# A 1-core hybrid decoder step: the stages of two token mixers laid at other k-tiles between the projection's matmuls

### What does this kernel compute?

```python
h = rmsnorm(x, norm1_w)
proj = h @ w_in                      # 2048 -> 8 GDN heads (q,k,v,z) and 8 HGRN2 heads (q,f,i,z), 128 wide each
# GDN, per head and chunk: A + I = strict lower(k_b k^T * decay) + I;  sol = solve(A + I, [v_b | k_b e^b])
#   v_new = U - W S;  o = (q e^b) S + (q k^T * decay) v_new;  S = e^bl S + (k e^(bl-b))^T v_new
# HGRN2, per head and chunk: f = lb + (1-lb) sigmoid(f);  b = cumsum(log f);  k = 1 - f
#   A[t,s] = sum_k q k exp(b_t - b_s);  o = (q e^b) S + A v;  S = e^bl S + (k e^(bl-b))^T v
og = gated_head_norm(o_gdn, z_gdn);  oh = gated_head_norm(o_hg, z_hg)
x = x + concat(og, oh) @ w_out
x = x + relu(rmsnorm(x, norm2_w) @ w_up)**2 @ w_down
return rmsnorm(x, final_w), states
```

### Which lines change?

GDN's chain is spread over k-tiles 25 to 52 of its half instead of 25 to 63; its closing norm (`out`) moves from k-tile 2 of the next half to 56, and HGRN2's forget gate (`gates`) from k-tile 3 of the next half to 60 of the same half. The sigmoid of HGRN2's z moves from `gates` to `gates_b` and `turn_v`. HGRN2's early stages move to k-tiles 2 to 14, and its levels and end from 24 to 58 to 16 to 57. For the last head, the splits of the first three k-tiles of the output projection are put behind the forget gate inside the last unit, the loads of GDN's outputs begin one unit earlier, k-tile 7 (the last GDN head) becomes the fifth in order, and the other splits and the fill steps are dealt out anew.

```diff
-K_ORDER = [7] + list(range(7)) + list(range(8, KT))
+K_ORDER = [0, 1, 2, 3, 7, 4, 5, 6] + list(range(8, KT))
-SPLITS = {"gdn_out": (0,), "gates": (1,), "gates_b": (2,), "turn_k": (3,), "stw": (4, 5), "diag": (6,), "l1": (7,), "l4": (8,),
-          "l8": (9,), "l16": (10,), "l32": (11,), "l64": (12,), "o": (13, 14), "out": (15,)}
+LATE_SPLITS = {"l2": (8,), "l4": (9,), "l8": (10,), "l16": (11,), "l32": (12,), "l64": (13,), "o": (14,), "out": (15,)}
+SPLITS_HI = {"gates_b": (3, 4), "turn_v": (5, 6), "turn_k": (7,), **LATE_SPLITS}
+SPLITS_LO = {"gates_b": (3, 4), "turn_v": (5,), "turn_k": (6,), "stw": (7,), **LATE_SPLITS}
-EARLY_AT = {"l2": 0, "l4": 1, "l16": 2, "l64": 3, "o": 4, "out": 5}
-FILL_TO = {"turn_v": 3, "turn_k": 4, "diag": 7, "l1": 12, "l2": 17, "l4": 22, "l8": 26, "l16": 30, "l32": 34, "l64": 39, "o": 45,
-           "out": 54, "st0": 71}
+EARLY_AT = {"l1": 0, "l2": 1, "l8": 2, "l32": 3, "o": 4, "out": 5}
+FILL_TO = {"gates_b": 3, "turn_v": 5, "turn_k": 6, "diag": 12, "l1": 16, "l2": 21, "l4": 26, "l8": 30, "l16": 34, "l32": 38, "l64": 43,
+           "o": 49, "out": 58, "st0": 71}
...
 GDN_STAGES = {"gates": 0, "norms": 14, "rows": 15, "scores": 20, "turn_v": 21, "turn_k": 22, "ws0": 23, "turn_r0": 24,
               **spread(["t1"] + T_STEPS + ["p64", "tp64", "vn0", "st0"]
-                       + [f"{s}_{c}" for c in range(1, NW) for s in ("ws", "vn", "st")], 25, 63)}
-HG_STAGES = {"gdn_out": 2, "gates": 3, "conv_in": 6, "gates_b": 9, "turn_v": 10, "turn_k": 18, "stw": 20, "diag": 22,
-             **spread([f"l{b}" for b in LEVELS] + ["o", "out", "st0"], 24, 58)}
+                       + [f"{s}_{c}" for c in range(1, NW) for s in ("ws", "vn", "st")], 25, 52),
+              "out": 56, "hg_gates": 60}
+HG_STAGES = {"gates_b": 2, "conv_in": 4, "turn_v": 6, "turn_k": 9, "stw": 12, "diag": 14,
+             **spread([f"l{b}" for b in LEVELS] + ["o", "out", "st0"], 16, 57)}
...
@@ loads (SyncE), after the last head
-            sp.wait_ge(s_unit, OUT_U0)
+            sp.wait_ge(s_unit, OUT_U0 - 1)
             sp.wait_ge(s_gmix, 16 * (HEADS - 1))
-            sp.wait_ge(s_hmix, 16 * (HEADS - 1))
...
+            sp.wait_ge(s_unit, OUT_U0)
+            sp.wait_ge(s_hmix, 16 * (HEADS - 1))
             mix_load(2)
             mix_load(3)
...
@@ ScalarE, head(); VectorE the same with split_lo
                         for st, pos in GDN_STAGES.items():
                             if pos // UK == j - 8:
-                                gdn(st, h, first)
+                                if st == "hg_gates":
+                                    hg("gates", h)
+                                    if h == HEADS - 1:
+                                        for n in range(3):
+                                            split_hi(n)
+                                else:
+                                    gdn(st, h, first)
```

More of the change, by code:

```diff
@@ L204 @@
 HG_PE = ["turn_v", "turn_k", "stw", "diag"] + [f"l{b}" for b in LEVELS] + ["o0", "o", "out", "st0"]
-HG_ACT = (["exp", "zexp", "ln", "lnlb", "sig", "zln", "zsig", "eb", "kdexp", "vt"] + [f"e{b}" for b in LEVELS]
+HG_ACT = (["exp", "ln", "lnlb", "sig", "eb", "kdexp", "zexp", "vt", "e1", "zln", "zsig"] + [f"e{b}" for b in INV]
           + ["o0", "o", "osq", "oln", "oexp"])
 LEVEL_DVE = [s for i, b in enumerate(LEVELS[1:]) for s in ([f"a{LEVELS[i]}", f"q{b}", f"kk{b}"] + ([f"arg{2 * b}"] if b < 64 else []))]
-HG_DVE = (["clamp", "zclamp", "g", "b", "k0", "k", "kdarg", "kd", "arg1", "vx", "kdt", "q1", "kk1", "arg2", "sc_0"]
+HG_DVE = (["clamp", "g", "b", "k0", "k", "kdarg", "kd", "arg1", "zclamp", "vx", "kdt", "q1", "kk1", "arg2", "sc_0"]
           + [f"sc_{c}" for c in range(1, NW)] + ["diag", "qe", "zs"] + LEVEL_DVE + ["a64"]
@@ L1129, in hg @@
                 W = lambda steps, name: steps.wait(pe, name, h)
-                if stage == "gdn_out":
-                    gdn("out", h, False)
-                elif stage == "conv_in":
+                if stage == "conv_in":
                     if next_first is not None:
@@ L1213, in head @@
                     else:
-                        after = mixer_at(GDN_STAGES, lambda st: gdn(st, h, first), j - 8)
+                        after = mixer_at(GDN_STAGES, lambda st: None if st == "hg_gates" else gdn(st, h, first), j - 8)
                     unit(h * 16 + (2 + j), j % 2, 1 + j // 2, h * 8 + (1 + j // 2), UK * (j % 2), j % 2 == 0, j % 2 == 1,
@@ L1503, in hg @@
                 done = hact.done
[L1504 to L1507, removed]
+                if stage == "gates":
+                    act.wait_ge(s_evac, h * 8 + 7)
                     done(A(hf[:, :], hf[:, :], ACT.Exp, scale=-1.0), "exp")
-                    done(A(ho[:, :], hz[:, :], ACT.Exp, scale=-1.0), "zexp")
                     gdve.wait(act, "y", h)
@@ L1515, in hg @@
                     done(A(heb, hl, ACT.Exp, scale=-1.0), "sig")
[L1516 to L1519, removed]
                 elif stage == "gates_b":
@@ L1525, in hg @@
                     done(A(hkd, hkd, ACT.Exp), "kdexp")
+                    act.wait_ge(s_evac, h * 8 + 9)
+                    done(A(ho[:, :], hz[:, :], ACT.Exp, scale=-1.0), "zexp")
                 elif stage == "turn_v":
@@ L1529, in hg @@
                     decays(1, h)
+                    W(hdve, "zclamp")
+                    done(A(ho[:, :], ho[:, :], ACT.Ln, bias=1.0), "zln")
+                    W(hact, "zln")
+                    done(A(ho[:, :], ho[:, :], ACT.Exp, scale=-1.0), "zsig")
                 elif stage == "turn_k":
@@ L1547, in hg, with split_hi @@
                     done(A(hl, hl, ACT.Exp, scale=-0.5), "oexp")
+            def split_hi(n):
+                k = K_ORDER[n]
+                if k in (7, 15):
+                    src = go if k == 7 else ho
+                    (gdve if k == 7 else hdve).wait(act, "y", HEADS - 1)
+                    A(h_hi[:, k, 0:NS], src[:, 0:NS], ACT.Copy)
+                    A(h_hi[:, k, NS:TN], src[:, T0:N], ACT.Copy).then_inc(s_k_hi, 1)
+                else:
+                    g = [i for i, (k0, k1) in enumerate(MIX_GROUPS) if k0 <= k < k1][0]
+                    act.wait_ge(s_mixin[g], 32)
+                    A(h_hi[:, k, 0:TN], h_lo[:, k, 0:TN].bitcast(F32), ACT.Copy).then_inc(s_k_hi, 1)
             def head(h, first):
@@ L1565, in _ @@
                 head(h, False)
-            def split_hi(n):
-                k = K_ORDER[n]
-                if k in (7, 15):
-                    src = go if k == 7 else ho
-                    (gdve if k == 7 else hdve).wait(act, "y", HEADS - 1)
-                    A(h_hi[:, k, 0:NS], src[:, 0:NS], ACT.Copy)
-                    A(h_hi[:, k, NS:TN], src[:, T0:N], ACT.Copy).then_inc(s_k_hi, 1)
-                else:
-                    g = [i for i, (k0, k1) in enumerate(MIX_GROUPS) if k0 <= k < k1][0]
-                    act.wait_ge(s_mixin[g], 32)
-                    A(h_hi[:, k, 0:TN], h_lo[:, k, 0:TN].bitcast(F32), ACT.Copy).then_inc(s_k_hi, 1)
             hi(OUT_U0 + 1, (OUT_U0 + 1) % RAW)
@@ L1585, in _ @@
                     hi(u_, u_ % RAW)
-                for n in SPLITS.get(st, ()):
+                for n in SPLITS_HI.get(st, ()):
                     split_hi(n)
@@ L2066, in hg @@
                     done(TS(hf[:, :], hf[:, :], BIG, None, ALU.min), "clamp")
-                    W(hact, "zexp")
-                    done(TS(ho[:, :], ho[:, :], BIG, None, ALU.min), "zclamp")
                     W(hact, "lnlb")
@@ L2079, in hg @@
                     done(end_arg(hkd, hb), "kdarg")
-                    if nxt is None:
-                        split_lo(1)
                     W(hact, "kdexp")
@@ L2085, in hg @@
                     level_arg(0, h)
+                    W(hact, "zexp")
+                    done(TS(ho[:, :], ho[:, :], BIG, None, ALU.min), "zclamp")
                 elif stage == "turn_v":
@@ L2089, in hg @@
                         dve.wait_ge(s_gmix, h * 16 + 16)
+                    else:
+                        dve.wait_ge(s_k_lo, KT + K_ORDER.index(7) + 1)
                     done(TT(hvx, hvt[:, 0:1, :].to_broadcast([P, SB + 1, P]),
@@ L2149, in save_last, with split_lo @@
                 gdve.done(dve.tensor_copy(last[:, :, n_:n_ + PRE], u[:, :, UW - PRE:UW]), "last")
+            def split_lo(n):
+                k = K_ORDER[n]
+                dve.wait_ge(s_k_hi, KT + n + 1)
+                h = h_hi[:, k, 0:TN].bitcast(F32)
+                if k in (7, 15):
+                    src = go if k == 7 else ho
+                    TT(h_lo[:, k, 0:NS], src[:, 0:NS], h[:, 0:NS], ALU.subtract)
+                    TT(h_lo[:, k, NS:TN], src[:, T0:N], h[:, NS:TN], ALU.subtract).then_inc(s_k_lo, 1)
+                else:
+                    TT(h_lo[:, k, 0:TN], h_lo[:, k, 0:TN].bitcast(F32), h, ALU.subtract).then_inc(s_k_lo, 1)
             def head(h, first):
@@ L2184, in head @@
                             if pos // UK == j - 8:
-                                gdn(st, h, first)
```

(12 more changed lines are left out.)

### What does the profiler show before the change?

One profiled execution on the slowest core, in us unless ns is written; L12 is line 12 of the kernel. 1 busy time (PEld: TensorE's weight loads), 2 busy tenths in 40 slices (PEclk: granted clock), 3 DMA queues, 4 the chain that ended last, 5 costly groups with the idle time before them and its releaser, 6 DMA issues.

```text
span 3073.1 us, 52508 instructions
## 1 busy us (share of the span) xinstructions
PE 2974.0 (97%) x22024; PEld 2918.8 (95%) x22024; DVE 2032.5 (66%) x2828; ACT 1202.3 (39%) x1522; POOL 316.9 (10%) x433
## 2 busy tenths in 40 slices
PE   7999999999999999979999999999998999999998
PEld 7999999999999999969999999999998999999998
DVE  5556463637464646545558777777778887878886
ACT  4333333323333333333334444444445444444454
POOL 5010101011101010110210000000000000000021
PEclk9999999999999999989999999999999999999999
DMA  7233563533232334343425444454448666666665
GB/s 211 56 82 64 74 67 53 84 59 83 60 75 61 82 61 82 67 128 104 121 82 153 145 145 156 138 163 136 158 141 276 194 193 196 197 192 192 195 194 192
DMA packets 514107, 392.61 MB, mean 128 GB/s; under 512 B 16752, under 2 KB 483904, under 8 KB 513872
## 3 DMA queue, kind: packets, MB, share of 16 engines
q1 hardware_dynamic: 462272, 268.86, 35.8%
q0 software_dynamic: 22832, 88.39, 7.9%
q10 hardware_dynamic: 28768, 32.00, 3.6%
HBM read 304.87 MB, written 84.33 MB: 127 GB/s over the span
## 4 chain that ended last, share of the span: by engine, by line
PE 86%; DVE 8%; ACT 3%; issue 2%; DMA 1%; POOL 0%; DVEq 0%; ACTq 0%; POOLq 0%
PE main L1267 38%; PE main L918 27%; PE mx L1267 6%; PE mx L1163 2%; PE mx L1062 1%; PE mx L1070 1%; PE mx L994 1%; PE mx L978 1%; DVE w_lo L1803 1%; DVE tmp L1911 1%; PE mx L1021 1%; PE mx L1029 1%; PE mx L1104 1%; PE mx L1170 0%; PE mx L1098 0%
## 5 line engine op out<-in xcount | busy, mean ns | idle before, releaser
L918 PE MATMUL main<-h_hi,w_hi 128*128 128x296 f32 (+1 forms) x2592 | 617.0, 320 | 21.8 <-DVE h_lo L2204 13.8
L1267 PE MATMUL main<-forms_a,w_hi 128*128 128x288 f32 x3072 | 617.9, 296 | 8.5 <-DVE forms_a L2390 4.6
L1267 PE MATMUL main<-forms_b,w_hi 128*128 128x288 f32 x3072 | 613.9, 295 | 7.2 <-DVE forms_b L2390 4.9
L918 PE MATMUL main<-h_lo,w_hi 128*128 128x296 f32 (+1 forms) x2592 | 570.3, 302 | 0.0
L918 PE MATMUL main<-h_hi,w_lo 128*128 128x296 f32 (+1 forms) x2592 | 568.9, 301 | 0.0
L1267 PEld LDWEIGHTS main<-forms_a,w_hi 128*128 128x128 f32 x3072 | 496.9, 189 | 9.6 <-issue 9.4
L1267 PEld LDWEIGHTS main<-forms_b,w_hi 128*128 128x128 f32 x3072 | 492.1, 188 | 8.5 <-issue 5.5
L1267 PE MATMUL main<-forms_a,w_lo 128*128 128x288 f32 x1536 | 456.3, 297 | 0.0
L918 PEld LDWEIGHTS main<-h_hi,w_hi 128*128 128x128 f32 x2592 | 420.5, 193 | 34.5 <-DVE h_lo L2204 15.4
L1267 PE MATMUL main<-forms_b,w_lo 128*128 128x288 f32 x1536 | 452.2, 294 | 0.0
L918 PEld LDWEIGHTS main<-h_lo,w_hi 128*128 128x128 f32 x2592 | 427.9, 192 | 0.0
(11 more groups left out here) (383 smaller groups left out, 3668.7 us busy)
## 6 DMA issues: line engine op xcount, KB each, us to landing
w_raw<-in_w_in SPq DMA_DIRECT2D x130, 512.0 KB, 8.2
w_raw<-in_w_up SPq DMA_DIRECT2D x128, 512.0 KB, 4.1
w_raw<-in_w_down SPq DMA_DIRECT2D x100, 512.0 KB, 4.4
u_forms<-ub POOLq DMA_DIRECT2D x32, 1152.0 KB, 6.7
z<-x_scratch SPq DMA_DIRECT2D x32, 576.0 KB, 7.0
x_scratch<-z POOLq DMA_DIRECT2D x31, 576.0 KB, 3.1
stage<-u_forms ACTq DMA_DIRECT2D x30, 576.0 KB, 4.1
w_raw<-in_w_out SPq DMA_DIRECT2D x32, 512.0 KB, 4.0
```

The source lines that it names most:

```text
L918: ins = mm(out[:, half, :], w[:, ring, k, :], x[:, kx, half * width:half * width + width], start=first and n == 0, stop=last_ and n == 2)
L1267: ins = mm(out, w[:, k, :], x[:, kx, :], start=i in (0, 1, 3) and k == 0 and n == 0, stop=k == KP - 1 and n == 2, skip_group_check=True)
```

### How long did it take before?

| | before |
|---|---|
| time, median of 3 (lowest to highest) | 3074.03 us (3073.93 to 3075.28) |
| profiled execution | 3074.89 us, span 3073.1 us |
| granted TensorE clock, mean | 0.986 |
| TensorE matmul / weight load busy | 2974.0 us (97%) / 2918.8 us (95%) |
| VectorE / ScalarE / GpSimd busy | 2032.5 (66%) / 1202.3 (39%) / 316.9 us (10%) |
| chain that ended last | PE 86%, DVE 8%, ACT 3%, issue 2%, DMA 1% |

### Did it help?

The edit cost 1.5% of the run time.

The changed kernel took 3119.2 us (median of 4, 3117.44 to 3121.99) against 3073.98 us: 1.0147 times as long, 95% interval 1.013 to 1.0165, or 45 us slower. The profiled execution took 3118.08 us.

The account below looks back on a forecast made before the run. The prediction took TensorE, busy 97% of the span, to set the time, so only its waits count: 3074 - 13 - 15 + 23 = 3069 us, range 3057 to 3084.

Parts of the forecast that it names:

- three terms: Stretch behind the last head 13 us less, HGRN2's first stages 15 us less, GDN's denser chain 23 us more.
- bad case: HGRN2's gates end too late in the short last unit, transposed-key waits stay, only the denser chain is felt: about 3085 us.
- the move of HGRN2's first stages: Moving them from the crowded start of a half cuts waits for transposed keys and state: 15 us less.
- Behind the last head: Last GDN matmul to the output projection's eighth k-tile: from 34.7 us to 20 to 22 us, 13 us less.
- Transposed keys and state: TensorE's 13.8 us of seven waits for transposed keys and 3.8 us for the state mostly go: 15 us less.
- GDN's denser chain: In all eight heads, dependent stages on one k-tile and a tighter state update make TensorE wait: 23 us more.
- three pairs: GDN stages t1 and p2, p8 and tp8, ws_2 and vn_2, each on one k-tile: about 2.4 us a head.
- hand-overs: In GDN's pairs, TensorE waits for two copies and a VectorE subtraction, each with its hand-over: about 2.4 us a head.
- the state update: In GDN's chain, with one k-tile less around it, it may add 0.5 us a head.

### Why was the prediction wrong?

It forecast 3069 us, with 3057 to 3084 as the range and 3085 us as the bad case; the kernel took 3119.2 us. Its three terms had the right signs. The step that failed: it took the waits of those three terms to be all that changes, and put the move of HGRN2's levels (k-tiles 24 to 58 before, 16 to 57 after) at nothing, without a reason. The loss came from there.

- **The missing term: HGRN2's levels stopped TensorE.** The prediction took the move of these stages to be free or helpful and priced only the move of HGRN2's first stages. But the new spread put l4 and l16 on k-tiles 1 and 2 of a unit. At the start of each of these units VectorE waits for ScalarE's high part of the next weight block and makes the low part (1.23 us), and only then comes to the level's operations. TensorE waited 2.3 us for l4, 1.4 us for l16 and 0.25 us for l64 in each of seven heads, 27.6 us together, and part of the matmuls behind these waits ran at half the granted clock. With l4, l8 and l16 moved by two or three k-tiles and nothing else, the changed kernel took 3074.16 us: nearly the whole loss came back, in the profiled span 28.0 us of idle and 16.9 us of busy time. With l4 alone put on k-tile 1 of a unit in the kernel before (and l8 one k-tile on), that kernel took 3104.82 us, 31 us more. So the place inside the unit is the main cause, shown in both directions. A smaller part has the same origin: one wait of 5.2 us in the first head, for a transpose that runs at l1's place, now k-tile 16 instead of 24. It stays when the three levels are moved and is gone with all of them at their old places.
- **The clock was left out.** The prediction said that the matmuls stay as they are. They did, but their busy time grew by 14.4 us, and a wait was priced by its length alone. How much of the 14.4 us is the clock's is not settled, since the kernel before has stretches at half clock of its own (mean granted clock 0.986 before, 0.988 after); the level matmuls alone went from 64.8 to 71.1 us. Against the kernel with the three levels moved (mean 0.992) the busy time was 16.9 us more.
- **The bad case named the wrong late stage.** It feared that HGRN2's gates would end too late in the last unit and that the waits for the transposed keys would stay. Those waits fell from 13.8 to 8.3 us.
- **Behind the last head, 13 us less were forecast.** The stretch to the seventh output step fell by 15.7 us, 1.0 us of it only moved. About 6 us came back behind it: waits for levels (4.3 us against 2.1), for a weight's low part (2.7 us) and for one more split (1.3 us) stand in the later steps, where before there was 2.1 us in all. That leaves about 9 us.
- **Transposed keys and state, 15 us less forecast.** It was 9.3 us: 5.5 and 3.8. For the state the reason was wrong: with the levels and the end of HGRN2 back at 24 to 58 and its first stages still moved, the 3.8 us stood there again. So they went with the last stages, not with the first.
- **GDN's denser chain, 23 us more forecast.** Its three pairs cost 13.9 us of waits, and the denser chain alone made the kernel before 13 us slower. The hand-overs were over-sized: 0.84, 0.53 and 0.38 us a head instead of 2.4 together, and the 0.5 us a head for the state update shows in no wait.

With the levels put back to their old places and all the rest kept, the kernel took 3067.22 us, 5 us faster than the kernel before in the same series (3072.25 us). The three forecast terms come as measured to about 9 + 9 us less and 14 us more, 4 us less in all where 5 us less were forecast. That agreement is luck: each term was mis-sized by 4 to 9 us, and the errors cancel. The term that was not there decided.

### What carries over to other kernels?

Where stages of several engines are pinned to places in a long matmul stream, look up for each moved stage what its feeding engine must do first at that place; the spacing of the stages says nothing of that. Moving three stages by two or three k-tiles was worth 45 us here. Count the clock with the wait: between those two kernels 28 us of idle time came with 17 us more of matmul time.

### What was not expected of the hardware?

After an idle stretch of 2.3 us TensorE's granted clock was 0.50 for some 6 us, and then 1.00 again. It isn't so behind each wait: behind the 2.33 us wait at 1257.21 us it stayed at 1.00, and it fell to 0.50 only from 1270.5 to 1273.8 us, after a further wait of 1.37 us. Five of the seven l4 waits, equal in length to 0.01 us, were followed by the lower level at once, two were not. The Trainium skill, "TensorE: Matmul & The Clock Gate", section "What's actually happening", says that a gate sets the clock by how busy the engine has been recently. The trace of the changed kernel agrees in so far as in the heads the clock fell only behind waits. In the kernel before with l4 on an early place it also fell with no wait near: from 3080.0 to 3083.3 us it was 0.50, behind 9.9 us in which TensorE is shown as busy throughout. What brings it down is not settled by these runs.
